# A transformer-like layer on 8 cores: weight units of 4 row blocks by 512 columns, k rows by VectorE transposes, attention's output chain one slot later

## The diff under test

A gate, up or in-projection unit becomes 4 row blocks by 512 columns, so that two units together serve four column blocks; only the last 256 gate and up columns stay as one unit of 8 row blocks. The slots follow: four gate blocks, then four up blocks, and TensorE waits for two units at the first block of four. VectorE's first step on a gate block moves from the up block's slot into the gate block's own, and `scr` has 4 places where it had 2. In the last tile of a prompt sequence k is projected ahead of q; VectorE transposes each k bank (128 x 512 fp32, in blocks of 32 x 32) into `ya`, and the SyncE queue, which also carries the weights, stores the rows as runs of 32 values. The second k matmuls, ScalarE's copies and GpSimd's stores of them go, for prompt tiles. The steps from attention's squares to the second norm's transposes are planned one slot later. The first feed-forward casts are issued in other slots. The sample tile's first 6 gate and 4 up units are loaded ahead, as 10 units were before.

```diff
 IN_ORDER = {"p": [0, 1, 4, 5, 2, 3, 6, 7, 8, 9, 10, 11, 12, 13, 14, 15],
+            "last": [0, 1, 4, 5, 2, 3, 6, 7, 12, 13, 14, 15, 8, 9, 10, 11],
             "s": [8, 9, 10, 11, 12, 13, 14, 15, 0, 1, 4, 5, 2, 3, 6, 7]}
...
-    for i, m in enumerate(IN_ORDER[T["kind"]]):
+    for i, m in enumerate(IN_ORDER["last" if prompt and T["last"] else T["kind"]]):
         put(18 + i if prompt else 16 + i + 4 * (i >= 8), "in", m)
     for b in range(T["nb"]):
         put(34 + b if prompt else 24, "v", b)
-        if T["last"]:
-            put(19 + b if prompt else 24, "k", b)
+        if T["kind"] == "s":
+            put(24, "k", b)
     if prompt:
         for m in range(4):
-            put(40 + 4 * m, "sqA", m)
+            put(41 + 4 * m, "sqA", m)
...
-        s = 40 + 4 * b if prompt else 56
+        s = 41 + 4 * b if prompt else 56
...
-        return ("gu"[s % 2], s // 2) if s < 2 * NF else ("d", (s - 2 * NF) // 11, (s - 2 * NF) % 11)
+        if s < 40:
+            return "gu"[s % 8 // 4], 4 * (s // 8) + s % 4
+        return ("gu"[(s - 40) // 2], 20 + s % 2) if s < 2 * NF else ("d", (s - 2 * NF) // 11, (s - 2 * NF) % 11)
+
+    gu_units = lambda f: (f // 4 * 2, f // 4 * 2 + 1) if f < 20 else (10,)
...
+    is_early = lambda j, kind, f: j == J - 1 and f < (12 if kind == "g" else 8)
...
-                    if ck[1] % 2 == 0 and j == J - 1 and ck[1] < NEX:
-                        early[ck[0], ck[1] // 2] = len(early)
-                    elif ck[1] % 2 == 0:
-                        f_loads.append([(j, ck[0], ck[1] // 2), (ck[0], j, ck[1] + 1), now + 2])
+                    if ck[1] % 4 == 0:
+                        last = min(ck[1] + 3, NF - 1)
+                        for i in gu_units(ck[1]):
+                            if is_early(j, *ck):
+                                early[ck[0], i] = len(early)
+                            else:
+                                f_loads.append([(j, ck[0], i), (ck[0], j, last), now + last - ck[1]])
...
-                if kind == "in" and a[0] % 2 == 0:
-                    m_loads.append([(p, "in", a[0] // 2), ("in", p, a[0] + 1)])
+                if kind == "in" and a[0] % 4 == 0:
+                    for kh in range(2):
+                        m_loads.append([(p, "in", a[0] // 2 + kh), ("in", p, a[0] + 3)])
...
-    direct_at = {(0, (29, 30, 36, 39, 40, 41, 42, 43, 44, 45)[i]): i for i in range(2 * NFW)}
-    direct_at |= {divmod(f_loads[i - NFW][2] - 1, NSLOTS): i for i in direct[2 * NFW:]}
+    direct_at = {(0, (15, 16, 17, 30, 34, 39, 40, 41, 42, 43)[i]): i for i in range(2 * NFW)}
+    direct_at = {at: [i] for at, i in direct_at.items()}
+    for i in direct[2 * NFW:]:
+        direct_at.setdefault(divmod(f_loads[i - NFW][2] - 1, NSLOTS), []).append(i)
...
+    order += [(p * NSLOTS + 30 + c, 4, c, ("krows", p, c)) for p in range(J - 1) if tiles[p]["last"] for c in range(4)]
...
-                return w_gu_r[kind][:, :, i[0] * 256:(i[0] + 1) * 256]
+                if i[0] == 10:
+                    return w_gu_r[kind][:, :, 2560:2816]
+                q, kh = divmod(i[0], 2)
+                return w_gu_r[kind][:, 4 * kh:4 * kh + 4, 512 * q:512 * q + 512]
             if kind == "in":
-                return w_in_r[:, :, i[0] * 256:(i[0] + 1) * 256]
+                q, kh = divmod(i[0], 2)
+                return w_in_r[:, 4 * kh:4 * kh + 4, 512 * q:512 * q + 512]
             if kind == "out":
...
-                if m % 2 == 0:
-                    m_loaded(p, "in", m // 2)
-                wv = mw[:, mslot[p, "in", m // 2] % NMW, :].rearrange("p (k a c) -> p a k c", k=8, a=2)
+                us = (m // 4 * 2, m // 4 * 2 + 1)
+                if m % 4 == 0:
+                    for n in us:
+                        m_loaded(p, "in", n)
+                wv = [mw[:, mslot[p, "in", n] % NMW, :].rearrange("p (k a c) -> p a k c", k=4, a=4) for n in us]
                 t = free(("in", p, m))
                 for k in range(8):
-                    i = pe.matmul(psM[t][:, TS], lhsT=wv[:, m % 2, k, :], rhs=actT[:, k, TS], start=(k == 0), stop=(k == 7))
+                    i = pe.matmul(psM[t][:, TS], lhsT=wv[k // 4][:, m % 4, k % 4, :], rhs=actT[:, k, TS], start=(k == 0), stop=(k == 7))
                 i.then_inc(m_filled[t], 1)
...
+                    i = a.activation(out=kT[:, c, T["woff"]:T["woff"] + T["ntok"]], in_=psM[t][:, TS], func=AF.Copy)
+                    if turned_k(T):
+                        i.then_inc(a_kc, 1)
+                    else:
+                        i.then_inc(m_taken[t], 1)
...
-                if ck[0] == "u":
+                if ck[0] == "g":
                     f = ck[1]
-                    tg, tu, s0 = fbank(("g", j, f)), fbank(("u", j, f)), scr[:, f % 2, TS]
+                    tg, s0 = fbank(("g", j, f)), scr[:, f % 4, TS]
                     v.wait_ge(a_tanh, NF * j + f + 1)
                     v.scalar_tensor_tensor(out=s0, in0=s0, scalar=1.0, in1=psF[tg][:, TS], op0=ALU.add,
                                            op1=ALU.mult).then_inc(f_taken[tg], 1)
+                elif ck[0] == "u":
+                    f = ck[1]
+                    tu, s0 = fbank(("u", j, f)), scr[:, f % 4, TS]
...
+            def key_rows(p, T, m):
+
+                c, t = m - 12, bank(("in", p, m))
+                if c == 0:
+                    v.wait_ge(d_yab, BLK[p])
+                v.wait_ge(a_kc, 4 * LAST[p] + c + 1)
+                v.transpose(out=ya[:, c, :], in_=psM[t][:]).then_inc(m_taken[t], 1)
...
+                        elif kind == "in" and x[0] >= 12 and turned_k(T):
+                            key_rows(p, T, x[0])
...
+                elif what == "krows":
+                    p, c = x
+                    wait_taken(sp, ("in", p, 12 + c))
+                    for gr in range(4):
+                        f0 = 128 * c + 32 * gr
+                        sp.dma_start(out=prompt_k[tiles[p]["s"]][:, f0:f0 + 32].rearrange("(b j) i -> j b i", j=32),
+                                     in_=ya[32 * gr:32 * gr + 32, c, :].rearrange("j (b i) -> j b i", i=32)).then_inc(s_kr, 16)
```

More of the change, by code:

```diff
@@ L34 @@
 NPT = 6
-NEX = 10
 NDIR = 34
@@ L196, in build @@
     J = len(tiles)
-    BLK, UN, GRP, KV, LAST = [0], [0], [0], [0], [0]
+    BLK, UN, GRP, KV, KR, LAST = [0], [0], [0], [0], [0], [0]
     for T in tiles:
@@ L203, in build @@
         KV.append(KV[-1] + (T["nb"] if T["last"] else 0))
+        KR.append(KR[-1] + 16 * (T["last"] and T["kind"] == "p"))
         LAST.append(LAST[-1] + T["last"])
@@ L305, in build @@
     order += [(mpos[m_loads[i][1]] - 2, 0, i, ("mkeep", i)) for i in range(NMIX)]
-    mixing_at = {divmod(mpos[m_loads[i - NMW][1]], NSLOTS): i for i in range(NMW, NMIX)}
+    mixing_at = {}
+    for i in range(NMW, NMIX):
+        mixing_at.setdefault(divmod(mpos[m_loads[i - NMW][1]], NSLOTS), []).append(i)
+    order += [(p * NSLOTS + 30 + c, 4, c, ("krows", p, c)) for p in range(J - 1) if tiles[p]["last"] for c in range(4)]
     order += [(xload_at[1, b] - NSLOTS // 2, -1, b, ("x", b)) for b in range(tiles[1]["nb"])]
@@ L340, in build @@
         biasN = sb("biasN", [64, 8, 64], BF16)
-        scr = sb("scr", [128, 2, 512])
+        scr = sb("scr", [128, 4, 512])
         gfin = sb("gfin", [128, D])
@@ L368, in build @@
         s_ext, s_bias, s_gfin, g_mask, d_ident = sem("ext"), sem("bias"), sem("gfin"), sem("g_mask"), sem("d_ident")
-        g_bias, p_factor, a_factor, d_p = sem("g_bias"), sem("p_factor"), sem("a_factor"), sem("d_p")
+        p_factor, a_factor, d_p = sem("p_factor"), sem("a_factor"), sem("d_p")
         s_cast = [sem("cast%d" % i) for i in range(NCAST)]
@@ L530, in build @@
         m_taken = [sem("m_taken%d" % i) for i in range(3)]
-        p_pv, p_dn = sem("p_pv"), sem("p_dn")
+        p_pv, p_dn, a_kc, s_kr = sem("p_pv"), sem("p_dn"), sem("a_kc"), sem("k_rows")
         a_sq1, a_ucb, a_gsq, a_e1, a_e2, a_tg, a_sqrt, a_sqA, a_sq2, a_tanh, a_sq3, a_cv = (
             sem("a_" + n) for n in ("sq1", "ucb", "gsq", "e1", "e2", "tg", "sqrt", "sqA", "sq2", "tanh", "sq3", "cv"))
-        d_xs1, d_cv, d_iu, d_gl, d_b, d_scan, d_yl, d_rc, d_fin, d_ssl, d_yab, d_xs2, d_y, d_ck, d_tail, d_st = (
-            sem("d_" + n) for n in ("xs1", "conv", "iu", "gl", "b", "scan", "yl", "rc", "fin", "ssl", "yab", "xs2", "y", "ck", "tail", "st"))
+        d_xs1, d_cv, d_iu, d_gl, d_b, d_scan, d_yl, d_rc, d_fin, d_yab, d_xs2, d_y, d_ck, d_tail, d_st = (
+            sem("d_" + n) for n in ("xs1", "conv", "iu", "gl", "b", "scan", "yl", "rc", "fin", "yab", "xs2", "y", "ck", "tail", "st"))
         g_t1, g_r1, g_hist, g_g1, g_g2, g_hp, g_y2, g_rl, g_sql, g_ta, g_sa, g_sca, g_t2, g_r2, g_t3, g_r3, g_z, g_w, g_si, g_yl = (
@@ L541, in build @@
         factor = lambda hg, kd: biasT[:].rearrange("p h c -> p (h c)")[:, (2 * hg + kd) * 512:(2 * hg + kd + 1) * 512]
+        turned_k = lambda T: T["kind"] == "p" and T["last"]
         held = lambda i: hT[:, 2 + 4 * i:6 + 4 * i, :].rearrange("p r c -> p (r c)")
@@ L657, in feed_forward @@
```

(49 more changed lines are left out.)

## The program it belongs to

```python
xn = rms_norm(x, norm_mix)
u, g, q, k, v = split(xn @ w_in)              # w_in: 1024 x 2560, five parts of 512
h = rg_lru(causal_conv(u))                    # gates, then a scan over time
mix = concat([rms_norm(gelu(g) * h), rms_norm(attend(q, k, v))]) @ w_out
x = x + mix
xn = rms_norm(x, norm_ffn)
x = x + (silu(xn @ w_gate) * (xn @ w_up)) @ w_down     # 1024 x 2816 twice, 2816 x 1024
# outputs: rms_norm(x), the conv and scan states, and k and v of each sequence's last 512 rows
```

## Baseline

| | before |
|---|---|
| time, median of 3 runs (lowest, highest) | 3274.68 us (3217.37, 3754.96) |
| the profiled execution's own time; its span | 3224.85 us; 3223.3 us (8 cores: 3201.1 to 3223.3) |
| busy: TensorE, VectorE, ScalarE, GpSimd | 3039.8, 1716.5, 1469.3, 877.4 us |
| TensorE busy in 0 to 180 us; granted clock by 60 us | 100.0 of 180 us; 0.97, 0.82, 0.87 |
| TensorE busy in 180 to 380 us | 189.5 of 200 us |
| TensorE busy in 1000 to 2900 us; DMA share there | 1870.6 of 1900 us; 0.56 |
| DMA share in 0 to 60, 60 to 120, 120 to 180, 180 to 380 us | 1.08, 1.08, 0.96, 0.93 |
| chain of waits that ended last | TensorE 86%, DMA 6%, issue 2%, ScalarE 2%, VectorE 2% |
| DMA packets: software queue (GpSimd's) | 79872 packets, 138.52 MB, 17.9% of 16 engines |

### Profiler output for the unedited kernel

The page is one execution under the profiler, slowest core; times in us unless marked ns, Lnnn a source line. Parts: engine busy times, 40 slices in busy tenths (PEclk is TensorE's granted clock), DMA queues, the critical chain, the costliest instruction groups (busy, mean ns, idle before and its releaser), DMA issues.

```text
span 3223.3 us, 59121 instructions; the slowest of 8 cores (3201.1 to 3223.3 us)
## 1 busy us (share of the span) xinstructions
PE 3039.8 (94%) x18054; PEld 1503.1 (47%) x18054; DVE 1716.5 (53%) x2670; ACT 1469.3 (46%) x2675; POOL 877.4 (27%) x1487
## 2 busy tenths in 40 slices
PE   5599999999999999999999999999999999999985
PEld 2244444454444445444444545444444544445443
DVE  4455554555655465555646555654656555555432
ACT  4345273553627354362625446273534627254341
POOL 5323242322313122241312223141222213132141
PEclk9899999999999999999999999999999999999997
DMA  9999989756555563755555374565647465553976
GB/s 160 171 197 169 196 181 218 204 135 200 160 174 170 162 185 112 223 173 167 169 175 180 122 220 134 183 187 160 187 142 211 135 193 170 164 181 104 278 215 198
DMA packets 203534, 569.47 MB, mean 177 GB/s; under 512 B 21528, under 2 KB 67680, under 8 KB 203232
## 3 DMA queue, kind: packets, MB, share of 16 engines
q1 hardware_dynamic: 122048, 426.36, 46.1%
q0 software_dynamic: 79872, 138.52, 17.9%
q10 hardware_dynamic: 1312, 0.81, 0.1%
HBM read 529.90 MB, written 68.24 MB: 186 GB/s over the span
## 4 chain that ended last, share of the span: by engine, by line
PE 86%; DMA 6%; issue 2%; ACT 2%; DVE 2%; POOL 1%; SPq 1%; ACTq 0%; DVEq 0%; POOLq 0%
PE psF L669 36%; PE psF L685 18%; PE psM L703 13%; PE psM L823 7%; PE psM L715 4%; PE psM L752 3%; DMA fw<-wsc 3%; PE psO L783 2%; PE psM L644 2%; PE psM L724 1%; DMA mw<-w_out 1%; DMA fw<-w_up 1%; DVE X L1239 1%; DMA mw<-w_in 1%; PE psM L807 1%
## 5 line engine op out<-in xcount | busy, mean ns | idle before, releaser
L669 PE MATMUL psF<-ffnT,fw 128*128 128x512 bf16 (+1 forms) x5744 | 1289.4, 374 | 24.9 <-DMA fw<-wsc 20.6
L669 PEld LDWEIGHTS psF<-ffnT,fw 128*128 128x128 bf16 x5744 | 544.6, 98 | 635.8 <-issue 36.0
L685 PE MATMUL psF<-fw,hT 128*128 128x512 bf16 (+1 forms) x2860 | 661.1, 382 | 3.8 <-DMA fw<-wsc 2.7
L703 PE MATMUL psM<-actT,mw 128*128 128x512 bf16 (+1 forms) x2176 | 494.7, 371 | 14.7 <-DMA mw<-w_in 9.6
L685 PEld LDWEIGHTS psF<-fw,hT 128*128 128x128 bf16 (+1 forms) x2860 | 276.9, 99 | 310.6 <-issue 15.9
L876 ACT ACTIVATE scr<-psF 128x512 f32<-128x512 f32 (+1 forms) x374 | 213.9, 572 | 433.9 <-PE psF L669 431.8
L1100 DVE SCALAR_TENSOR_TENSOR hT<-scr,psF 128x512 bf16<-128x512 f32 (+1 forms) x374 | 247.0, 660 | 259.0 <-PE psF L669 225.6
L1094 DVE SCALAR_TENSOR_TENSOR scr<-scr,psF 128x512 f32<-128x512 f32 (+1 forms) x374 | 245.3, 656 | 245.3 <-ACT scr L876 243.9
L703 PEld LDWEIGHTS psM<-actT,mw 128*128 128x128 bf16 x2176 | 207.2, 98 | 266.0 <-issue 25.6
L1308 POOL TENSOR_SCALAR st<-st 128x1 f32<-128x1 f32 (+1 forms) x195 | 49.2, 252 | 973.2 <-ACT xsb L1039 500.7
L995 ACT ACTIVATE pT<-psM 128x512 bf16<-128x512 f32 x464 | 251.9, 595 | 84.8 <-PE psM L752 81.1
(11 more groups left out here) (173 smaller groups left out, 3339.7 us busy)
## 6 DMA issues: line engine op xcount, KB each, us to landing
fw<-wsc SPq DMA_DIRECT2D x492, 512.0 KB, 5.8
mw<-wsc SPq DMA_DIRECT2D x234, 512.0 KB, 5.8
y_prompt<-X POOLq DMA_DIRECT2D x64, 512.0 KB, 7.9
tmp<-x_prompt POOLq DMA_DIRECT2D x56, 512.0 KB, 8.1
X<-x_prompt POOLq DMA_DIRECT2D x56, 512.0 KB, 5.3
wsc<-fw SPq DMA_DIRECT2D x27, 512.0 KB, 9.8
fw<-w_down POOLq DMA_DIRECT2D x17, 512.0 KB, 12.0
fw<-wsc SPq DMA_DIRECT2D x32, 256.0 KB, 3.2
```

The source lines that it names most:

```text
L669: i = pe.matmul(psF[t][:, TS], lhsT=wv[:, f % 2, k, :], rhs=ffnT[:, k, TS], start=(k == 0), stop=(k == 7))
L685: i = pe.matmul(psF[t][0:nr, :], lhsT=hT[:, kf, b * 128:b * 128 + nr], rhs=wv[:, kf % 4, :], start=(kf == 0), stop=(kf == NF - 1))
L703: i = pe.matmul(psM[t][:, TS], lhsT=wv[:, m % 2, k, :], rhs=actT[:, k, TS], start=(k == 0), stop=(k == 7))
```

## Expected

TensorE was taken to bound the kernel between 1000 and 2900 us, the DMA engines ahead of 180 us. The terms, -30 - 10 - 10 + 10 + 12 = -28 us, took 3223 to about 3195 us, range 3145 to 3260.

## On the chip

Change in run time: +3.7%.

The kernel became slower: its time stands to that of before as 1.0371, 95% interval 1.0287 to 1.0455. The median of all 9 runs is 3407.62 us and the fastest 3326.51; in several runs of both kernels one half of the chip had a lower clock and a longer time, and the ratio leaves those out. The prediction was 3195 us with a range up to 3260.

What follows compares the result with a forecast made beforehand.

Steps and rivals of the forecast that it cites:

- 53% busy share: VectorE, busy for 53% of the span, was to take the transposes of k; no time was added for them.
- two units wanted at once: Feed-forward weights requested four slots ahead, 7.4 us, beside a 5.8 us landing: waits grow by about 10 us.
- The second computation of k: On TensorE's path, 32 matmuls in each of four tiles go, 7.6 us for 32: a gain of 30 us.
- The later output chain: Waits ahead of the transposes of attention's output and the scores, 12.3 and 8.5 us, shrink: a gain of 10 us.
- The start: Ahead of 180 us, fewer packets for in-projection casts and output weights: a gain of 10 us, called unsure.
- The k rows through the weights' queue: Runs of 128 bytes, 8,192 packets a tile, partly hidden by the ring: a cost of 3 us a tile, 12 in all.
- The slower side: k rows delay weights 20 us a tile, shorter lead costs 4 us in 16 passes: about 3317 us; chance 0.09.

## Looking back

### Why the prediction was wrong

The main cause of the slowdown is the regrouping of gate and up, in two ways of about equal size: VectorE's first step on a gate block came a slot too early, and two weight units were wanted at once. With that step one slot later and the old gate and up units the kernel took 3215.4 us, 0.9988 of before, where the whole change is at 1.0371. With everything of gate and up put back and the other parts kept, it took 3195.0 us, 0.993 of before.

The step that failed most is one that the prediction passed over. It took VectorE's 53% busy share as room enough, and named only the transposes of k as new work there (16 of 0.71 us each). It gave no price to the gate step's move into the gate block's own slot. The step then waits for a tanh that ScalarE reaches only after that slot's matmuls and all that stands ahead of the tanh; where the scan begins, two table loads of 1.28 us are part of that. VectorE works in program order, so the scan and conv steps behind the gate step wait as well: the scan began 3.5 us after its input was there, where it had been 0.5. VectorE's wait for the tanh rose from 244 to 530 us, and the gates' matmuls, far down that chain, from 0.8 to 41.4 us of waiting for conv's result. With that one step moved a slot later the kernel took 3257.4 us, 1.0127 of before: 2.4% of the time back with no work taken away. The Trainium skill, ScalarE: Activation LUTs, section "What ACT_TABLE_LOAD costs", gives about 1283 ns for the load itself; the trace agrees with 1.28 us.

The second failed step was a size. The prediction saw that two units wanted at once leave a lead of four slots, 7.4 us, against a median landing of 5.8 us, and added 10 us of waits. They grew by 43.5 us, from 20.6 to 64.1, at slots 0 and 12 of most passes. The median landing stayed at 5.7 us, but the units waited for at these two places landed in 6.8 to 11.0 us in passes 3 to 15: the median hid them, and the wait ahead of slot 0 was not counted at all, though slot 0 now wants a unit whose ring place slot 1 wanted before. With the old units in the new order those waits were 13.8 us and the time 3271.8 us, 1.0166 of before.

A third term was missing: what a wait does to the matmuls behind it. After a wait of 2.30 us, 96 matmuls took 22.57 us, where the same 96 of another pass, at full clock, took 20.88; TensorE's busy time grew by 8 us although 31 us of matmuls were gone, and its mean granted clock fell from 0.985 to 0.978.

The other steps, one by one:

- The second computation of k, 30 us: 31.2 us of matmuls went, and with gate and up undone the first 32 slots of the four passes that held them are 6.6 us shorter, 26 us in all. But the prediction let VectorE take the transposes for nothing, and in the same passes slots 32 to 43 are 2.7 us longer, 11 us in all, with new waits for conv's result and for ScalarE's copies of q. Whether the transposes or the new order of k ahead of q makes them was not separated.
- The later output chain, 10 us: the waits that it aimed at went. With gate and up undone, the slots from 32 on take 1.13 us less in a pass that holds neither the first nor the last tile of a sequence, an estimated 18 us in 16 passes. The step was right, and the size if anything too small.
- The start, 10 us: it went the other way. The wait for the output weights fell from 15.9 to 5.0 us, that for the in-projection weights rose from 9.6 to 22.1, and the first gate matmul came at 168 us for 162. With gate and up and their casts undone it came at 160.
- The k rows through the weights' queue, 12 us: their packets did appear (33,408 more under 512 bytes), each store landed in 4.5 us (median), and no wait for weights stands in the slots where they leave. The kernel with gate and up undone keeps them and is faster than before.
- The slower side came out at 3317 us, near the measured 3326.5, by luck in part. The shorter lead stood in it at 64 us, about what the old units gave back (2.05% of 3217 us, 66 us). But the rest was weights held up by the k rows, 80 us, of which no trace shows any where the k rows leave, and VectorE's order, about half of the loss, was not in it; the side had a chance of 0.09.

### What to carry to other kernels

When a step moves to an earlier place in an engine's program, ask what it waits for there and what stands behind it: a free engine is blocked by its next instruction, not by its load. When units are regrouped, write down for each ring place the slot in which it comes free and the slot in which its next unit is wanted, at the emptiest stretch of the pass and across its seam, and compare with a landing well above the median. A busy share or a median of the whole span answers neither.

### What the runs showed of the hardware

Short waits can cost more than themselves. The granted clock and TensorE's busy time behind the waits at 1923.8 and 1948.9 us of the changed kernel (columns: stretch, length, busy us with counts of TensorE, its weight loads, VectorE, ScalarE and GpSimd, granted clock, DMA share, GB/s):

```profile
1924.00:1934.00 10.00, 10.00 (x40) 4.23 (x39) 4.76 (x6) 5.49 (x10) 2.12 (x5) 0.83 0.29 88
1934.00:1945.00 11.00, 11.00 (x53) 5.00 (x51) 6.63 (x9) 1.44 (x3) 3.36 (x6) 1.00 1.01 308
1949.00:1954.00 5.00, 5.00 (x20) 2.03 (x20) 1.35 (x2) 0.00 (x0) 0.28 (x1) 0.72 0.64 228
```

Right behind a wait of 2.30 us the mean is 0.83 over 10 us, a mix of the two levels, 1.2 and 2.4 GHz, and then it is 1.00 again; the matmuls lose 1.7 us, so a wait of 2.30 us cost 4.0. Not every wait did this: behind one of 1.82 us at slot 0 and one of 2.48 us at slot 12 of pass 15 the granted clock was full. The Trainium skill, TensorE: Matmul & The Clock Gate, section "HAM oscillation — how this bites in real kernels", describes an array that starts cold again behind DMA waits of about 3 to 5 us; in this trace it did so behind a wait of 2.30 us, with the 0.83 above.

Stores in runs of 128 bytes, 512 to a transfer of 64 KB, landed in 4.5 us beside the weights of the same queue, where the kernel before stored the same rows from GpSimd's queue, 256 KB at a time, in 3.7 us. They are slower by the byte, and no wait for weights stands where they leave.
